# Six hi buffers and six raw slots instead of four and eight, and five chunks of the convolution's input split

## The chip, the cores and the metric

The kernel runs on all 8 cores of one Trainium2 chip. Every core holds the whole program and computes 64 of the 512 rows of the output, with no exchange between the cores. The time is device microseconds of the slowest core. All numbers of a trace below are of core 1, the slowest in the profiled execution, unless another core is named.

## The reference

Two layers over x (512 x 1024). Each normalizes x, projects it with one input matrix, runs a token mixer beside a cross-attention into 256 memory rows, projects both out, adds to x, and then runs a SwiGLU of hidden width 2816. Layer 0's mixer is a gated linear recurrence, layer 1's a convolution module:

```
u = a * sigmoid(gate)                   # a, gate: halves of hn @ b_w_in
y = causal depthwise conv (31 taps) + dw_b
yn = layernorm(y); m_out = silu(yn)
x = x + concat(m_out, x_out) @ w_out
hn = rmsnorm(x, norm_ffn_g)
x = x + (silu(gu[:, :F]) * gu[:, F:]) @ ffn_w_down
```

## The kernel before

The weights are laid out on the host in 114 chunks of 128 partitions x 2048 f32 (1 MB), in the order in which they are used: `i, q, fz, xq0, kv0, g, keys1a, out0, keys1b, gu0` (22 chunks), `down0` (11), `vals1a, conv` (6), `conv3` (2), `xq1` (2), `vals1b, out1` (6), `gu1` (22), `down1` (11). conv+2 means the third chunk of `conv`. Only vals1b is fetched out of that order: after conv+1 and ahead of conv+2 (`FETCHES`).

SyncE issues one transfer per chunk, in order, into a ring of raw slots: `RAW` = 8 slots, and ten more that lie in places which other tensors leave free for a time (`raw_more`; `ADDED` names the chunk with which each comes in, and `fetch` has its extra wait). `fetch(n)` waits until the chunk that last held the slot is used (`BEFORE[n]`), so in gate/up of layer 0 it waits for the chunk twelve places back.

A chunk is used in one of two ways. Split: ACT writes a float32r copy, the hi part, into one of `HI` = 4 buffers (`hi`, line 547), then DVE writes raw minus hi over the raw slot, the lo part (`lo`, line 907). TensorE multiplies with float32r matmuls, three for each f32 product with full rows (`exact`, lines 1340 to 1342: hi x hi, lo x hi, hi x lo) and two where both parts of the rows stand side by side (`both`, lines 1346 and 1347). Unsplit (`WHOLE`): TensorE multiplies the raw chunk in plain f32 (`whole_rows`, line 1674, in the convolution's input; four matmuls, each recorded as two). `hi(n)` waits for the landing of the chunk and for TensorE to be done with the split chunk `HI` places back.

ACT and DVE each run one program in an order written out by hand. In most stages they split the chunk three places (`AHEAD` = 3) ahead of the one that TensorE uses. In layer 0's down this is the loop over `c` in `range(NB - 2)`, nine steps, which takes down0+3 to down0+10 and vals1a. Then follows layer 1's start. ACT: table load, hi(conv+1), squares of x, hi parts of the normalized unit (`hn1H`, line 750), root, hi(conv+2), hi(vals1b). DVE: wait for down0's end, the residual add of x (`renew`, line 1136), lo(conv+1), norm_gain (line 932), lo parts of the unit (`hn1L`, line 1174), lo(conv+2), lo(vals1b). TensorE: first half of vals1a, transposes of x (`turn(MIX1)`, waits for the add), second half of vals1a, then the convolution's input: conv+0 unsplit, conv+1 and conv+2 split, the others unsplit. `split_rows` also waits for `hn1L`, `whole_rows` does not.

Beside the convolution's input DVE adds the bias and the root (`glu`, line 1185), ACT takes the sigmoid (line 763), DVE multiplies (`urow`, line 1192), TensorE transposes (`unit_turn`, line 1660), ACT copies (`ub`, line 757), and ACT, DVE and GpSimd multiply the taps (ACT at line 769), which DVE sums. `c_sum` counts those sums; some fetches of gu1 wait for them.

In the first layer `query` (Silu) and `query_row` stand on ACT behind hi(fz+2), then hi(fz+3) and the first sigmoid of f; DVE makes `nkd` of it (line 1040), which TensorE transposes at line 1462.

Of the kernel before, what the change touches and what calls it, by code (L numbers as in the profile page):

```python
# [37 lines left out]
NB = FH // 256  # L38
# [25 lines left out]
FIRST, STORE = {}, []  # L64
for _name, _n, _at in USES:
    FIRST[_name] = len(STORE)
    STORE += range(_at, _at + _n)
RAW, HI = 8, 4


WHOLE = [FIRST["conv"]] + list(range(FIRST["conv"] + 3, FIRST["xq1"] + 2)) + [FIRST["out1"], FIRST["out1"] + 1, FIRST["gu1"] + 1, FIRST["down1"] + 3]
SPLIT = [n for n in range(NCH) if n not in WHOLE]
PLACE = {n: i for i, n in enumerate(SPLIT)}

# [3 lines left out]
VALUE_SLOT = RAW + 9  # L78
AT_VALUE = FIRST["xq0"]
AT_STATE = FIRST["g"] + 1  # L80
AT_OUT = FIRST["gu0"] + 3
AT_REST = FIRST["gu0"] + 9
ROWS_END = FIRST["conv"] + 2
AT_ROW0 = FIRST["conv"] + 21
AT_BIAS = FIRST["conv"] + 17
AT_MEM = FIRST["conv"] + 23
AT_ROW2 = FIRST["conv"] + 20
AT_ROW1 = FIRST["conv"] + 22
AT_KEY = FIRST["conv"] + 26
ADDED = {AT_VALUE: VALUE_SLOT, AT_STATE: MIX_SLOT, AT_STATE + 1: ROW_SLOTS[0], AT_STATE + 2: ROW_SLOTS[1], AT_OUT: ROW_SLOTS[2],  # L90
         AT_REST: REST_SLOT, AT_ROW0: ROW_SLOTS[0], AT_BIAS: BIAS_SLOT, AT_MEM: MEM_SLOTS[0], AT_MEM + 1: MEM_SLOTS[1],
         AT_ROW2: ROW_SLOTS[2], AT_ROW1: ROW_SLOTS[1], AT_KEY: KEY_SLOT}

# [3 lines left out]
for _n in FETCHES:  # L97
# [4 lines left out]
    else:  # L102
        _slot = _held.pop(0)
        while _slot == MIX_SLOT or _slot == VALUE_SLOT and _n > FIRST["out0"] + 1 or _slot in ROW_SLOTS and ROWS_END <= _n < AT_ROW0:
            _slot = _held.pop(0)
# [3 lines left out]
BEFORE = [max([m for m in range(n) if SLOT[m] == SLOT[n]], default=None) for n in range(NCH)]  # L109
HELD = [sum(SLOT[m] == SLOT[n] for m in range(n + 1)) for n in range(NCH)]  # L110
AHEAD = 3
WARM_UP = 11
KEEP_WARM = 7
KEEP_UP = 2
# [23 lines left out]
def build():  # L138
# [9 lines left out]
    with ExitStack() as ctx:  # L148
# [167 lines left out]
        CONV = [FIRST["conv"], FIRST["conv"] + 2, FIRST["conv"] + 4, FIRST["conv3"]]  # L316
# [94 lines left out]
        def _(sp):  # L411
            def fetch(n):
# [6 lines left out]
                if n == AT_STATE:  # L419

                    sp.wait_ge(st_acc, NH)
                if n == AT_OUT:

                    sp.wait_ge(o_acc, 1)
                if n == AT_REST:

                    sp.wait_ge(chunk_done, FIRST["out0"] + 6)
                if n == AT_ROW0:

                    sp.wait_ge(c_sum, SUMMED[6])  # L430
                if n == AT_BIAS:

                    sp.wait_ge(c_glu, 4)
                if n == AT_MEM:

                    sp.wait_ge(chunk_done, FIRST["vals1b"] + 1)
                if n == AT_ROW2:

                    sp.wait_ge(c_sum, SUMMED[4])
                if n == AT_ROW1:  # L440

                    sp.wait_ge(c_sum, SUMMED[7])
                if n == AT_KEY:

# [94 lines left out]
        def _(act):  # L539
            A = nc.scalar.activation  # L540

            def hi(n):
                i = PLACE[n]
                act.wait_ge(landed[SLOT[n]], 16 * HELD[n])
                if i >= HI:
                    act.wait_ge(chunk_done, SPLIT[i - HI] + 1)
                A(wH[:, i % HI, :], raw_slots[SLOT[n]], ACT.Copy).then_inc(hi_ready, 1)  # L547

            def ahead(n):
                if n in PLACE and PLACE[n] + AHEAD < len(SPLIT):  # L550
                    hi(SPLIT[PLACE[n] + AHEAD])

# [12 lines left out]
            def root(u):  # L565
                act.wait_ge(n_ms, u + 1)
                A(sm(RT, u), sm(MS, u), ACT.Sqrt).then_inc(n_root, 1)
# [34 lines left out]
            def table_for(func):  # L602

                A(sm(spare[0]), sm(ONE), func)
                spare[0] += 1
# [110 lines left out]
            def hidden_hi(j):  # L716
                act.wait_ge(act_tr[0], j + 1)
                A(actH[:, 2 * j:2 * j + 2, :], ps[:, 4 + j % 2, 0:256].rearrange("p (k t) -> p k t", t=P),
                  ACT.Copy).then_inc(act_hi[0], 1)
# [17 lines left out]
                if j:  # L737
                    hidden_hi(j - 1)
            for c in range(NB - 2):
                ahead(FIRST["down0"] + c)  # L740
                if c == 2:
                    hidden_hi(NB - 1)

            table_for(ACT.Sqrt)
            hi(FIRST["conv"] + 1)
            square(MIX1)
            for half in range(2):
                ks = slice(4 * half, 4 * half + 4)
                act.wait_ge(n_gain, 2 * MIX1 + half + 1)
                A(hn1H[:, ks, :], hn1[:, ks, :], ACT.Copy).then_inc(unit_hi, 1)  # L750
            root(MIX1)
            hi(FIRST["conv"] + 2)
            hi(FIRST["vals1b"])

            def unit_copy(j):
# [135 lines left out]
        def _(dve):  # L891
# [8 lines left out]
            def lo(n):  # L900
                i = PLACE[n]
                dve.wait_ge(hi_ready, i + 1)
                if n == FIRST["i"]:
                    dve.wait_ge(own_done, 1)
                if n == FIRST["i"] + 1:
                    dve.wait_ge(v_acc, 1)
                V.tensor_tensor(lo_slots[SLOT[n]], raw_slots[SLOT[n]], wH[:, i % HI, :].bitcast(F32), ALU.subtract).then_inc(lo_ready, 1)  # L907

            def ahead(n):
                if n in PLACE and PLACE[n] + AHEAD < len(SPLIT):  # L910
                    lo(SPLIT[PLACE[n] + AHEAD])

# [247 lines left out]
                if j:  # L1160
                    hidden_lo(j - 1)
            for c in range(NB - 2):
                ahead(FIRST["down0"] + c)
                if c == 2:
                    hidden_lo(NB - 1)
            dve.wait_ge(chunk_done, FIRST["vals1a"])
            renew(6)
            lo(FIRST["conv"] + 1)
            norm_gain(MIX1)
            mean(MIX1)  # L1170
            for half in range(2):
                ks = slice(4 * half, 4 * half + 4)
                dve.wait_ge(unit_hi, half + 1)
                V.tensor_tensor(hn1L[:, ks, :], hn1[:, ks, :], hn1H[:, ks, :].bitcast(F32), ALU.subtract).then_inc(unit_lo, 1)
            lo(FIRST["conv"] + 2)
            lo(FIRST["vals1b"])

            dve.wait_ge(in_rows1, 16)
# [151 lines left out]
        def _(pe):  # L1330
# [97 lines left out]
            def warm_up(times):  # L1428

                for i in range(times):  # L1430
                    mm(ps[:, 0, 0:P], ident[:, :], ident[:, :], start=True, stop=True)

            warm_up(WARM_UP)
            turn(0)
# [39 lines left out]
            for c in range(4):  # L1474
                n = FIRST["fz"] + c
# [193 lines left out]
            def whole_rows(n, c, bank, first=0, last=4):  # L1669

                pe.wait_ge(landed[SLOT[n]], 16 * HELD[n])
                for kk in range(first, last):
                    k = 4 * c + kk
                    ins = mm(ps[:, bank, :], hn1[:, k, :], whole(n, kk), start=(k == 0), stop=(k == KT - 1))  # L1674
                if last == 4:
                    ins.then_inc(chunk_done, 1)

            def split_rows(n, c, bank):

                pe.wait_ge(unit_lo, c + 1)  # L1680
                for kk in range(4):
                    ready(n, kk)
                    k = 4 * c + kk
                    ins = exact(ps[:, bank, :], (hn1H[:, k, :], hn1L[:, k, :]), part(n, kk), k == 0, k == KT - 1)
                ins.then_inc(chunk_done, 1)

            whole_rows(CONV[0], 0, 0)
            split_rows(CONV[0] + 1, 1, 0)
            split_rows(CONV[1], 0, 1)
            unit_turn(0)  # L1690
            whole_rows(CONV[1] + 1, 1, 1)
            pe.wait_ge(c_glu, 1)
            whole_rows(CONV[2], 0, 0)
            unit_turn(1)
            whole_rows(CONV[2] + 1, 1, 0)
            pe.wait_ge(c_glu, 2)
# [125 lines left out]
            for j in range(NB):  # L1822
                if j >= 4:
                    pe.wait_ge(r_gu, j - 3)
                for c in range(2):
                    n = FIRST["gu1"] + 2 * j + c
# [119 lines left out]
```

## Time and profile before

| | us |
|---|---|
| median of the runs shown | 499.8 |
| lowest and highest of the 3 runs | 480.6, 500.18 |
| profiled execution, its own time | 483.33 |
| its span (core 1) | 481.8 |
| spans of the other cores | 477.4 to 479.3 |

| engine | busy us | share of the span |
|---|---|---|
| TensorE matmul | 464.7 | 96% |
| DVE | 368.9 | 77% |
| ACT | 319.6 | 66% |
| GpSimd | 22.9 | 5% |
| DMA queue of SyncE | | 78% of 16 engines |

The shares are means over stages with different limits. A chain of waits follows the work back from the last instruction; the slices and windows show a stretch for itself; a timeline shows an engine's instructions, and in brackets the idle time ahead of one and what ended it. For a transfer the profile tells the issue, on SyncE, and the time from issue to landing.

### The profile page before, as it was taken

How to read it: one execution, taken by the hardware profiler on the slowest of the kernel's cores; microseconds unless marked ns; L12 is line 12 of the kernel's file. 1: busy time of each engine (PE TensorE's matmuls, PEld its weight loads, DVE VectorE, ACT ScalarE, POOL GpSimd, SP SyncE). 2: the span in 40 equal slices, each digit the busy share in tenths (PEclk: the TensorE clock that was granted, in tenths of full speed). 3: DMA queues.
4: the chain of work that ended last, by engine and by line, in shares of the span. 5: the costliest groups of instructions: out<-in, count | busy, mean ns of one | idle time of the engine just before them, and what ended most of it. 6: DMA issues, size and time to landing. Idle time of an engine off the chain costs nothing.

```text
span 481.8 us, 6880 instructions; the slowest of 8 cores (477.4 to 481.8 us)
## 1 busy us (share of the span) xinstructions
PE 464.7 (96%) x2274; PEld 367.9 (76%) x2274; DVE 368.9 (77%) x370; ACT 319.6 (66%) x416; POOL 22.9 (5%) x36
## 2 busy tenths in 40 slices
PE   6899999999999999999999999999999999999994
PEld 6388888888899899988788888876458557877772
DVE  2479875755585687877899998766787977999983
ACT  3636358632434447838987777756997878998952
POOL 0004500000000000000000000000240000000001
PEclk9899999999999999999999999999999999999998
DMA  7999169520079852489999999999999999999911
GB/s 211 320 325 326 56 187 313 199 88 0 1 234 307 333 176 87 176 263 324 347 326 333 345 335 343 338 341 337 339 333 336 333 345 335 333 338 344 353 51 22
DMA packets 17827, 125.68 MB, mean 261 GB/s; under 512 B 1976, under 2 KB 2112, under 8 KB 2944
## 3 DMA queue, kind: packets, MB, share of 16 engines
q1 hardware_dynamic: 17792, 125.24, 78.0%
q8 instruction: 19, 0.31, 0.3%
q14 instruction: 16, 0.13, 0.1%
HBM read 124.97 MB, written 0.26 MB: 260 GB/s over the span
## 4 chain that ended last, share of the span: by engine, by line
PE 78%; issue 7%; ACT 7%; DVE 4%; DMA 3%; SPq 0%; DVEq 0%; ACTq 0%
PE ps L1340 17%; PE ps L1342 16%; PE ps L1341 16%; PE ps L1674 6%; ACT wH L547 4%; DMA raw<-weights 3%; PE ps L1346 3%; PE ps L1513 3%; PE ps L1347 2%; PE ps L1769 2%; PE ps L1360 1%; PE ps L1411 1%; PE ps L1469 1%; PE ps L1415 1%; PE ps L1421 1%
## 5 line engine op out<-in xcount | busy, mean ns | idle before, releaser
L907 DVE TENSOR_TENSOR wL<-raw,wH 128x2048 fp32r<-128x2048 f32 x68 | 154.9, 2291 | 16.2 <-ACT wH L547 10.6
L547 ACT ACTIVATE wH<-raw 128x2048 fp32r<-128x2048 f32 x68 | 129.7, 1917 | 19.7 <-PE ps L1342 12.0
L907 DVE TENSOR_TENSOR lo_more<-raw_more,wH 128x2048 fp32r<-128x2048 f32 x34 | 77.7, 2291 | 7.0 <-ACT wH L547 6.9
L547 ACT ACTIVATE wH<-raw_more 128x2048 fp32r<-128x2048 f32 x34 | 64.8, 1914 | 3.7 <-PE ps L1342 2.4
L1340 PE MATMUL ps<-wH,hfH 128*128 128x512 f32 x88 | 35.4, 402 | 0.3 <-DVE lo_more L907 0.3
L1346 PE MATMUL ps<-wH,hf 128*128 128x512 f32 x84 | 34.4, 409 | 1.0 <-DVE hf L939 0.3
L1341 PE MATMUL ps<-wH,hfL 128*128 128x512 f32 x88 | 34.4, 391 | 0.0
L1340 PE MATMUL ps<-wH,hnH 128*128 128x512 f32 x72 | 28.9, 401 | 0.1
L1341 PE MATMUL ps<-wH,hnL 128*128 128x512 f32 x72 | 28.0, 389 | 0.0
L1340 PE MATMUL ps<-hnH,wH 128*128 128x512 f32 x64 | 25.6, 400 | 0.0
L1342 PE MATMUL ps<-hnL,wH 128*128 128x512 f32 x64 | 25.0, 391 | 0.0
L1341 PE MATMUL ps<-hnH,wL 128*128 128x512 f32 x64 | 24.9, 389 | 0.0
L1674 PE MATMUL ps<-raw,hn 128*128 128x512 f32 x56 | 24.9, 592 | 0.0
L662 ACT ACTIVATE sig<-ps,cst_sb 128x512 f32<-128x512 f32 x8 | 5.5, 691 | 25.5 <-PE ps L1342 25.5
L1342 PE MATMUL ps<-wL,hfH 128*128 128x512 f32 x56 | 21.9, 391 | 0.0
L1342 PE MATMUL ps<-wL,hnH 128*128 128x512 f32 x56 | 21.8, 390 | 0.0
L1346 PEld LDWEIGHTS ps<-wH,hf 128*128 128x128 f32 x84 | 15.8, 188 | 7.0 <-issue 4.2
L1340 PEld LDWEIGHTS ps<-wH,hfH 128*128 128x128 f32 x88 | 16.5, 188 | 4.4 <-issue 1.3
L1674 PEld LDWEIGHTS ps<-raw,hn 128*128 128x128 f32 x56 | 10.4, 190 | 11.6 <-issue 11.5
L1341 PEld LDWEIGHTS ps<-wH,hfL 128*128 128x128 f32 x88 | 16.6, 188 | 3.1
L1347 PE MATMUL ps<-lo_more,hf 128*128 128x512 f32 x48 | 18.8, 392 | 0.0
L1340 PE MATMUL ps<-memH,wH 128*128 128x256 f32 x64 | 18.3, 286 | 0.0
(307 smaller groups left out, 1023.5 us busy)
## 6 DMA issues: line engine op xcount, KB each, us to landing
raw<-weights SPq DMA_DIRECT2D x78, 1024.0 KB, 16.6
raw_more<-weights SPq DMA_DIRECT2D x36, 1024.0 KB, 16.9
bias_rows<-rows SPq DMA_DIRECT2D x2, 1024.0 KB, 15.0
xrow<-xw SPq DMA_DIRECT2D x3, 512.0 KB, 14.7
mrow<-mem SPq DMA_DIRECT2D x1, 1024.0 KB, 25.9
x<-xw SPq DMA_DIRECT2D x1, 512.0 KB, 4.8
out<-res SPq DMA_DIRECT2D x1, 256.0 KB, 3.0
cst_sb<-cst SPq DMA_DIRECT2D x1, 182.5 KB, 5.9
```

The lines of the kernel that those rows point to most:

```text
L547: A(wH[:, i % HI, :], raw_slots[SLOT[n]], ACT.Copy).then_inc(hi_ready, 1)
L662: A(sig[:, h % 2, :], ps[:, h % 2, :], ACT.Sigmoid, bias=c1("fz", h)).then_inc(z_sig, 1)
L907: V.tensor_tensor(lo_slots[SLOT[n]], raw_slots[SLOT[n]], wH[:, i % HI, :].bitcast(F32), ALU.subtract).then_inc(lo_ready, 1)
L1340: mm(to, a[0], b[0], start=start, stop=False)
L1341: mm(to, a[1], b[0], start=False, stop=False)
L1342: return mm(to, a[0], b[1], start=False, stop=stop)
L1346: mm(to, a, b[0], start=start, stop=False)
L1347: return mm(to, a, b[1], start=False, stop=stop)
L1360: ins = nc.tensor.transpose(ps[:, 6 + g % 2, k * P:(k + 1) * P], scaled(u)[:, (4 * half + k) * P:(4 * half + k + 1) * P], ident[:, :])
L1513: ins = mm(ps[:, 6 + lv % 2, h * OWN:(h + 1) * OWN].rearrange("p (n l) -> p n l", l=L), kb[:, h, :], later, start=True, stop=True)
L1674: ins = mm(ps[:, bank, :], hn1[:, k, :], whole(n, kk), start=(k == 0), stop=(k == KT - 1))
L1769: ins = mm(ps[:, 6 + b, :], xo1[:, 2 * c + kk, :], whole(n, 2 * kk + b), start=(c == 0 and kk == 0), stop=False)
```

## The change

Two buffers of 8 KB per partition move from the raw ring to the hi parts: `RAW` 8 to 6, `HI` 4 to 6. In gate/up of layer 0 a fetch then waits for the chunk ten places back, in the convolution's input six. The chunks at which the added slots come in move two places forward, and with them their extra waits on SyncE. conv+0, conv+3 and conv+4 are split as well. Layer 0's down takes twelve splits in its nine steps: at c = 4, 6 and 8 one more than before, so that conv+0, conv+1 and conv+2 come in it too; conv+3, conv+4 and vals1b then stand where conv+1, conv+2 and vals1b stood.

```diff
-RAW, HI = 8, 4
-WHOLE = [FIRST["conv"]] + list(range(FIRST["conv"] + 3, FIRST["xq1"] + 2)) + [...]
+RAW, HI = 6, 6
+WHOLE = list(range(FIRST["conv"] + 5, FIRST["xq1"] + 2)) + [...]
-AT_OUT = FIRST["gu0"] + 3
-AT_REST = FIRST["gu0"] + 9
+AT_OUT = FIRST["gu0"] + 1
+AT_REST = FIRST["gu0"] + 7
...
+FURTHER = (4, 6, 8)
+DOWN_SPLITS = [[SPLIT[PLACE[FIRST["down0"]] + AHEAD + i] for i in range(c + sum(e < c for e in FURTHER), c + 1 + sum(e <= c for e in FURTHER))]
+               for c in range(NB - 2)]
...
             for c in range(NB - 2):
-                ahead(FIRST["down0"] + c)
+                for n in DOWN_SPLITS[c]:
+                    hi(n)
...
-            hi(FIRST["conv"] + 1)
+            hi(FIRST["conv"] + 3)
             square(MIX1)
...
-            hi(FIRST["conv"] + 2)
+            hi(FIRST["conv"] + 4)
             hi(FIRST["vals1b"])
...
             for c in range(NB - 2):
-                ahead(FIRST["down0"] + c)
+                for n in DOWN_SPLITS[c]:
+                    lo(n)
...
             renew(6)
-            lo(FIRST["conv"] + 1)
+            lo(FIRST["conv"] + 3)
...
-            lo(FIRST["conv"] + 2)
+            lo(FIRST["conv"] + 4)
...
-            whole_rows(CONV[0], 0, 0)
+            split_rows(CONV[0], 0, 0)
             split_rows(CONV[0] + 1, 1, 0)
             split_rows(CONV[1], 0, 1)
             unit_turn(0)
-            whole_rows(CONV[1] + 1, 1, 1)
+            split_rows(CONV[1] + 1, 1, 1)
             pe.wait_ge(c_glu, 1)
-            whole_rows(CONV[2], 0, 0)
+            split_rows(CONV[2], 0, 0)
```

The starts of the seven added slots of layer 1 (`AT_ROW0`, `AT_BIAS`, `AT_MEM`, `AT_ROW2`, `AT_ROW1`, `AT_KEY`) are each two chunks earlier too.

## Rows read from the trace of the kernel before

**Rows 1.** The page: head, and the DMA engines' busy tenths in 40 slices.
```profile
span 481.8 us, 6880 instructions; the slowest of 8 cores (477.4 to 481.8 us)
...
DMA  7999169520079852489999999999999999999911
```

**Rows 2.** Matmuls of line 1340 in 285.4 to 316: ns min/median/max, first and last start.
```profile
L1340 PE MATMUL ps<-wH,actH x44: 389/389/483, 285.5 to 315.1; 128*128 128x512 f32 x44
```

**Rows 3.** Chain of waits: start us, us, what.
```profile
88.12 0.52 PE ps L1462 x3
...
322.33 3.43 PE ps L1674 x8
...
372.16 8.80 PE ps L1769 x16
```

**Rows 4.** The page's groups: busy us, mean ns | idle before and its releaser.
```profile
L907 DVE TENSOR_TENSOR wL<-raw,wH 128x2048 fp32r<-128x2048 f32 x68 | 154.9, 2291 | 16.2 <-ACT wH L547 10.6
L547 ACT ACTIVATE wH<-raw 128x2048 fp32r<-128x2048 f32 x68 | 129.7, 1917 | 19.7 <-PE ps L1342 12.0
```

**Rows 5.** Windows: length; busy PE, PEld, DVE, ACT, POOL; granted clock; DMA share, GB/s.
```profile
201.00:206.00 5.00, 5.00 (x23) 4.13 (x23) 4.76 (x4) 3.85 (x2) 0.00 (x0) 1.00 0.00 0
206.00:207.00 1.00, 1.00 (x6) 0.82 (x5) 1.00 (x1) 0.49 (x1) 0.00 (x0) 1.00 0.76 229
215.00:315.00 100.00, 98.95 (x468) 81.46 (x467) 86.39 (x63) 78.53 (x66) 0.00 (x0) 1.00 1.00 336
372.00:376.00 4.00, 3.84 (x5) 1.63 (x6) 3.24 (x7) 2.89 (x7) 0.00 (x0) 0.57 1.00 334
...
458.00:463.00 5.00, 5.00 (x19) 3.29 (x18) 4.37 (x2) 0.73 (x1) 0.00 (x0) 1.00 0.23 98
```

**Rows 6.** ACT's timeline: start, us, line, op, tiles, count, idle before and its releaser.
```profile
77.80 0.62 ACT L577 ACTIVATE qrow<-ps 128x512 f32<-128x512 f32 x1
...
312.20 1.92 ACT L547 ACTIVATE wH<-raw 128x2048 fp32r<-128x2048 f32 x1 [0.86 <-DMA raw<-weights]
...
331.54 0.39 ACT L757 ACTIVATE ub<-ps 128x256 f32<-128x256 f32 x1 [1.67 <-PE ps L1660]
...
342.99 0.42 ACT L763 ACTIVATE glu<-glu 128x256 f32<-128x256 f32 x1 [0.38 <-DVE glu L1185]
...
352.80 0.39 ACT L757 ACTIVATE ub<-ps 128x256 f32<-128x256 f32 x1 [0.32 <-PE ps L1660]
...
462.27 1.92 ACT L547 ACTIVATE wH<-raw 128x2048 fp32r<-128x2048 f32 x1 [4.56 <-PE ps L1347]
```

**Rows 7.** The fetch of conv+2 (window 305.1 to 305.3): issue, and time to landing.
```profile
L446 SPq DMA_DIRECT2D raw<-weights x1: 328/328/328, 305.2 to 305.2; - x1
...
DMA to landing us min/median/max: 13.0/13.0/13.0
```

**Rows 8.** DVE's timeline, columns as in rows 6.
```profile
87.31 0.56 DVE L1040 SCALAR_TENSOR_TENSOR nkd<-sig,run 128x384 f32<-128x384 f32 x1
...
316.08 1.29 DVE L1136 TENSOR_TENSOR x<-ps,x 128x512 f32<-128x512 f32 x2 [3.86 <-PE ps L1342]
317.29 2.28 DVE L907 TENSOR_TENSOR wL<-raw,wH 128x2048 fp32r<-128x2048 f32 x1
...
321.03 0.69 DVE L1174 TENSOR_TENSOR hn1L<-hn,hn1H 128x512 fp32r<-128x512 f32 x1
...
328.61 0.75 DVE L1185 SCALAR_TENSOR_TENSOR glu<-ps,small,bias_rows 128x512 f32<-128x512 f32 x1 [0.34 <-PE ps L1342]
```

**Rows 9.** SyncE's timeline: issue of the second bias rows.
```profile
203.80 0.33 SPq L468 DMA_DIRECT2D bias_rows<-rows  x1
```

**Rows 10.** Core 7: the add of x in 310 to 320; the fetch of conv+2.
```profile
L1136 DVE TENSOR_TENSOR x<-ps,x x2: 681/686/692, 313.6 to 314.2; 128x512 f32<-128x512 f32 x2
...
L446 SPq DMA_DIRECT2D raw<-weights x1: 327/327/327, 302.7 to 302.7; - x1
...
DMA to landing us min/median/max: 14.4/14.4/14.4
```

More of the change, by code:

```diff
@@ L67 @@
     STORE += range(_at, _at + _n)
-RAW, HI = 8, 4
-WHOLE = [FIRST["conv"]] + list(range(FIRST["conv"] + 3, FIRST["xq1"] + 2)) + [FIRST["out1"], FIRST["out1"] + 1, FIRST["gu1"] + 1, FIRST["down1"] + 3]
+RAW, HI = 6, 6
+WHOLE = list(range(FIRST["conv"] + 5, FIRST["xq1"] + 2)) + [FIRST["out1"], FIRST["out1"] + 1, FIRST["gu1"] + 1, FIRST["down1"] + 3]
 SPLIT = [n for n in range(NCH) if n not in WHOLE]
@@ L80 @@
 AT_STATE = FIRST["g"] + 1
-AT_OUT = FIRST["gu0"] + 3
-AT_REST = FIRST["gu0"] + 9
+AT_OUT = FIRST["gu0"] + 1
+AT_REST = FIRST["gu0"] + 7
 ROWS_END = FIRST["conv"] + 2
[L84 to L89, printed above, removed]
+AT_ROW0 = FIRST["conv"] + 19
+AT_BIAS = FIRST["conv"] + 15
+AT_MEM = FIRST["conv"] + 21
+AT_ROW2 = FIRST["conv"] + 18
+AT_ROW1 = FIRST["conv"] + 20
+AT_KEY = FIRST["conv"] + 24
 ADDED = {AT_VALUE: VALUE_SLOT, AT_STATE: MIX_SLOT, AT_STATE + 1: ROW_SLOTS[0], AT_STATE + 2: ROW_SLOTS[1], AT_OUT: ROW_SLOTS[2],
```

## The prediction

> **What bounds the kernel now.** I read the page's slices first [rows 1]: the DMA row stands at 9 from a little after 200 us to 460, so in the second half there are two things that can set the pace, the engines and the stream of weights. Then the pace of each per chunk (1 MB of weights). The TensorE takes a split chunk as twelve matmuls: in layer 0's down 44 first-of-three matmuls start between 285.5 and 315.1 us [rows 2], that is 29.6 / 43 / 3 = 0.229 us each, 2.75 us a chunk. An unsplit f32 chunk costs 3.43 us, as 8 records do in the chain of waits [rows 3]. ACT needs 1.92 us for a chunk's hi part and DVE 2.29 us for its lo part [rows 4]. The stream moves 336 GB/s from 215 to 315 us [rows 5], 1.049 MB / 336 = 3.12 us a chunk. So here the weights are the slowest of the four, and the kernel lives on chunks fetched ahead; that stock is smallest around 312 us, where ACT waits for a landing for the first time, after a long stretch of waits for TensorE (at 312.20 [rows 6]). From there to 357 us the chain of waits is TensorE alone, from x's turn through the convolution's input.
>
> **The change, part by part.**
>
> *Three chunks split instead of unsplit.* conv+0, conv+3 and conv+4: 3 x (3.43 - 2.75) = 2.1 us less of TensorE on the path. Each costs 1.92 us of ACT and 2.29 us of DVE more. These are put into layer 0's down, nine steps of 2.75 us: DVE makes 12 lo parts there instead of 9, 27.5 us of about 30. As work that fits. As a wait it does not, and this is the main step.
>
> *What ACT and DVE wait for before they reach the residual add.* The last step asks for conv+1 and conv+2, on both engines, ahead of everything else in their programs. On DVE the add of x (line 1136) is queued behind lo(conv+2); on ACT the squares are queued behind hi(conv+2) and then behind hi(conv+3). conv+2 is fetched after vals1b; before, it is issued at 305.2 and lands 13.0 us later, at 318.2 [rows 7], while DVE starts the add at 316.08 [rows 8]. In that order: hi 318.2 to 320.2, lo to 322.5, the add (1.29 us) to 323.8 instead of 317.4. An earlier request can't help: it now waits for down0+5, whose end is 285.5 + 6 x 2.75 = 302.0 against 305.2, and what counts is its place in a stream that doesn't pause. Then lo(conv+3), which takes the place of lo(conv+1) at 317.29 [rows 8]: its chunk lands one place later (318.2 + 3.1 = 321.3), hi to 323.3, lo behind the add from 323.8 to 326.1 instead of 319.57. norm_gain, hi and lo of the unit (2.2 us to the end of the first lo, 321.03 + 0.69 against 319.57 [rows 8]) give the first hn1L at 328.3. conv+0 used to read hn1 unsplit and started at 322.33 [rows 3]; now it waits for hn1L, at about 328.4: 6.1 us later. TensorE stands idle meanwhile: it has only half of vals1a to do, and the turn of x needs the add.
>
> *From there to the taps.* Two of the split chunks come before the first unit's turn or beside it. glu(0) on DVE is behind lo(conv+4) and lo(vals1b): with hi(conv+4) at 328.2 to 330.1, the two end at 330.1 + 4.6 = 334.7, where glu(0) stood at 328.61 before [rows 8]. 0.75 for it, 0.42 for the sigmoid, half a us for the product and the handovers make 2.0: the turn is at 336.7, so ub's first copy goes from 331.54 [rows 6] to about 337.2, +5.7. TensorE alone would regain more (+6.1 - 2.1 = +4.0), but then ACT is the longer one: from 332 to 358 it works on taps with only 0.38 and 0.32 us of idle (at 342.99 and 352.80 [rows 6]), so it keeps 5.7 - 0.7 = 5.0 us, and DVE's sums and the softmax wait for its taps. **+5.0 us**, bounds 4.0 (TensorE alone) and 6.1.
>
> *Six ring slots instead of eight.* In gate/up each fetch waits for the chunk ten places back, not twelve. That costs nothing while the stream is saturated, as it is from 206 on (at conv+2 a transfer still takes 13.0 us from issue to landing, four chunks [rows 7]). It costs once, before: the DMA engines are idle from 201 to 206 [rows 5], since gu0+2 and gu0+3 have been fetched by then and the second bias rows go out at 203.80 [rows 9], their data from 206.2, 2.4 us after the issue. With six slots those two chunks wait for out0+0 and out0+1: the bias rows' issue waits for out0+1 as well, so 203.7 for the second and, a split chunk earlier, 201.0 for the first. gu0+2 then flows 203.4 to 206.5, gu0+3 to 209.7, and the bias rows begin at 209.7 instead of 206.2. The whole stream is 3.4 us late from there on and, being saturated, hands it to conv+2's landing and so to the add. **+3.4 us.** Bounds: 2 us if the two start sooner, 6.2 us (two chunks) if none of the idle time takes them. Until about 310 the delay lies in the stock of landed chunks: ACT's idle time before its hi parts was mostly for TensorE [rows 4], that is for one of four buffers, and with six it waits for that no more.
> [...]
>
> *The same in the first 90 us.* fz+2 and fz+3 wait for q+0 and q+1, not i+2 and i+3: two chunks of TensorE, 5.5 us, later. They had some of that in hand; my estimate is that fz+2 lands about 3 us after the time at which ACT took it. q's Silu, the second q row (77.80 [rows 6]) and the first sigmoid come behind it, the sigmoid about 1 us late with hi(fz+3). DVE's nkd ends at 87.87 and TensorE takes it at 88.12 [rows 3, 8], so little is in hand: **+0.6 us**, bounds 0 and 3.
>
> *Clock.* After some 8 us without a matmul TensorE's clock will fall to its lower level. In 372 to 376 the granted clock is 0.57 (1.2 GHz part of the time) after thin work [rows 5]; there 16 records took 8.80 us where 2 x 3.43 = 6.86 is the price at 2.4 GHz [rows 3], 1.9 us lost. Here 1.3 us of that lies under the wait for hn1L. **+0.4**, bounds 0 and 1.9. The Trainium skill ("TensorE: Matmul & The Clock Gate", Part 1: The HAM clock gate) says that the throttled state is the default and activity releases it; taken at its word every core pays the full price here, an estimated 1.5 us more than my sum if nothing covers it.
>
> *Fetches from conv+5 on.* They wait for vals1a, conv+0 and so on, six chunks back. The stream runs dry at about 328 and is then paced by TensorE, but a chunk is used six chunks (17 us or more) after its place comes free, and 13.0 us is the price of a transfer with others ahead of it, so nothing. SP's other waits (for c_sum, c_glu and vals1b) come two chunks earlier in order and hold gu1+1 to gu1+3, which are used 20 us later. In gate/up 1 DVE is full and its program unchanged. At the end six hi buffers take away ACT's 4.56 us wait for TensorE [rows 6], but TensorE works through without a gap there, so 0.1 at most.
>
> *Other cores.* On core 7 the add starts at 313.6 and conv+2 lands at 302.7 + 14.4 = 317.1 [rows 10]: 3.5 us apart, not 2.1. It pays 1.4 us more than core 1 and ended 2.5 us before it; the slowest of eight will be a little worse than core 1 by itself. **+0.3.**
>
> **Sum.** 5.0 + 3.4 + 0.6 + 0.4 + 0.3 = +9.7 us on 483.3, the profiled execution's own time (span 481.8 [rows 1] and 1.5 around it): **493.0 us**, 2.0% more. The median of the three runs shown is 499.8, with one at 480.6 and one at 500.2; the profile is of the lower kind, and the same 9.7 us on the median are 509.5.
>
> **Rivals.**
> 1. *The stream is not late.* If the two chunks find room in the idle stretch, conv+2 lands as before and only the order costs: 5.0 + 0.6 + 0.4 = 6.0, 489.3 us. For it: 5 us of idle DMA; against: they may not be issued before 201.0.
> 2. *Faster or level, the other side.* The landing of conv+2 is not waited for, and only the cheaper matmuls are left: -2.1, 481.2 us. This decides if conv+2 lands before 316.08 - 4.3 = 311.8. The rows have it at 318.2; that is 6.4 us less over the 34 chunks since 206, 0.19 us a chunk below its 3.12.
> 3. *The weights set the end as well.* The stream starts anew at about 330 and must then deliver the last chunk in time. Now it runs out in 458 to 463 (98 GB/s of 336 [rows 5]: at 459.5, 2 us more to the landing), and the last hi starts at 462.27 + 2 x 1.9 = 466.1 [rows 6]: 4.5 us in hand. If the fetches, paced by c_sum and TensorE, lose three chunks against the engines, 9.4 - 4.5 = 4.9 us come on top: 497.9 us.
>
> **How the numbers follow.** Forecast 0.74 (its own range 488 to 499), rival 1 0.12, rival 2 0.04, rival 3 0.10. About 2% is what a measurement of this kernel can tell from no change, and the forecast lies on that line: of its 0.74 I give 0.43 to over 2%. With rival 3: slower 0.53. Within 2%: 0.31 + 0.12 + 0.01 = 0.44. Faster: 0.03, though no case reaches it by a price of its own. The range must also take in that the three runs shown lie 19.6 us apart with one program: 486 (rival 1 less 3) to 512 (509.5 and 2.5 for the clock and the bounds).
>
> **What would show it.** In the profile after: ACT's hi of conv+2 ended by a DMA landing, not by TensorE; DVE's add of x starting 5 to 10 us after down0's last matmul instead of at once; an idle stretch of some 8 us on TensorE ahead of x's turn, with a lower clock behind it; the bias rows landing 3 us later; split chunks at 2.75 us in the convolution. Wrong would be: the add within 1 us of down0's end, or conv+2 landing no later than 318 with the stall above 7 us.

## The result, and the profile after

| | before | after |
|---|---|---|
| median of the runs | 490.58 us (4 runs, 480.6 to 500.18) | 510.19 us (4 runs, 490.67 to 525.03) |
| profiled execution, its own time | 483.33 | 490.67 |
| its slowest span | 481.8 (core 1) | 489.1 (core 4) |
| median span of its eight cores | 478.06 | 486.85 |

The kernel is slower. In the executions that can be compared the ratio is 1.0191, with a 95% interval of 1.0134 to 1.0248, so the loss is certain, and whether it is over 2% is not. The medians mix in executions in which the cores of a die ran at a lower clock and took 20 us and more longer; where a span is compared below, it is the median over all cores of all executions of a kernel whose mean granted clock was above 0.96.

The profile after is of core 4, as are its rows unless another core is named. Its page, the head, the slices and the groups of the splits:

```profile
span 489.1 us, 6922 instructions; the slowest of 8 cores (485.0 to 489.1 us)
...
PE   6999999999999999999999999839999999999994
...
PEclk9999999999999999999999999959999999999998
DMA  7995099222397435799999999946999999999951
...
L912 DVE TENSOR_TENSOR wL<-raw,wH 128x2048 fp32r<-128x2048 f32 x63 | 143.4, 2289 | 16.2 <-ACT wH L551 15.7
L551 ACT ACTIVATE wH<-raw 128x2048 fp32r<-128x2048 f32 x63 | 119.6, 1913 | 15.2 <-DMA raw<-weights 14.6
...
L551 ACT ACTIVATE wH<-raw_more 128x2048 fp32r<-128x2048 f32 x42 | 79.9, 1915 | 14.6 <-DMA raw_more<-weights 14.6
```

Two slices out of 40 are new, the 27th and the 28th (318 to 342 us): TensorE falls to 3 tenths, its clock to 5, the DMA engines to 4 and 6, where they had stood at 9 [rows 1]. And ACT's hi parts are no longer held up by TensorE [rows 4] but by landings. DVE's timeline through the first of the two slices:

```profile
316.33 2.29 DVE L912 TENSOR_TENSOR wL<-raw,wH 128x2048 fp32r<-128x2048 f32 x1 [0.72 <-ACT wH L551]
323.14 2.29 DVE L912 TENSOR_TENSOR lo_more<-raw_more,wH 128x2048 fp32r<-128x2048 f32 x1 [4.52 <-ACT wH L551]
325.36 1.28 DVE L1141 TENSOR_TENSOR x<-ps,x 128x512 f32<-128x512 f32 x2
326.55 2.28 DVE L912 TENSOR_TENSOR wL<-raw,wH 128x2048 fp32r<-128x2048 f32 x1
...
338.51 0.75 DVE L1191 SCALAR_TENSOR_TENSOR glu<-ps,small,bias_rows 128x512 f32<-128x512 f32 x1 [1.15 <-PE ps L1348]
```

The row at 323.14 is lo(conv+2). The add of x stands right behind it, with no idle time of its own; before, it waited for TensorE alone [rows 8]. What lo(conv+2) waits for is on ACT, and what ACT waits for is the landing, in ACT's timeline and in the fetch itself:

```profile
314.31 1.92 ACT L551 ACTIVATE wH<-raw 128x2048 fp32r<-128x2048 f32 x1 [1.10 <-DMA raw<-weights]
321.13 1.91 ACT L551 ACTIVATE wH<-raw_more 128x2048 fp32r<-128x2048 f32 x1 [4.90 <-DMA raw_more<-weights]
```
```profile
L450 SPq DMA_DIRECT2D raw_more<-weights x1: 327/327/327, 300.3 to 300.3; - x1
...
DMA to landing us min/median/max: 20.7/20.7/20.7
```

The fetch is issued 2.6 us sooner than on this core before (302.8) and lands 4.6 us later (316.4 then): most of the 20.7 us, as of core 1's 13.0 us [rows 7], is the wait for the transfers ahead of it, and the earlier issue gained nothing. TensorE, meanwhile:

```profile
326.30 1.94 PE L1366 MATMUL ps<-ident,x 128*128 128x128 f32 x8 [9.80 <-DVE x L1141]
327.89 0.78 PE L1346 MATMUL ps<-wH,memH 128*128 128x512 f32 x1
...
332.78 0.40 PE L1346 MATMUL ps<-wH,hn1H 128*128 128x512 f32 x1
```

And the windows of core 4, with the columns of [rows 5]:

```profile
201.00:206.00 5.00, 5.00 (x23) 4.14 (x23) 5.00 (x4) 5.00 (x3) 0.00 (x0) 1.00 0.95 311
...
320.00:325.00 5.00, 0.00 (x0) 0.00 (x0) 1.85 (x1) 3.84 (x4) 0.00 (x0) 0.50 0.59 223
325.00:330.00 5.00, 3.70 (x13) 3.35 (x14) 5.00 (x7) 3.02 (x4) 0.00 (x0) 0.50 0.02 8
330.00:335.00 5.00, 5.00 (x18) 3.97 (x18) 3.74 (x6) 4.60 (x6) 0.31 (x1) 0.77 0.07 11
...
458.00:463.00 5.00, 4.84 (x25) 3.63 (x24) 5.00 (x6) 2.94 (x4) 0.00 (x0) 1.00 1.00 342
```

From 325 to 335 the DMA engines of core 4 carry next to nothing. The ring is full: conv+4 lands at 326.6, and the next fetch, that of conv+5, needs the slot of vals1a, whose second half TensorE takes only behind the turn of x, to 332.9. SyncE issues it right then:

```profile
333.02 0.33 SPq L450 DMA_DIRECT2D raw<-weights  x1
```

On the other cores the stream thins out as well: from 320 to 335 the eight cores carry 81 to 175 GB/s where 336 is the pace, a loss of 7 to 11 us. At 458 to 463 the DMA engines still run at full rate where they had run out before [rows 5]; the last chunk lands at 471.4 instead of 461.3 (medians), 10.1 us later.

The steps of the work on all eight cores, each read in the timeline of its core, as medians:

| us | before | after | later by |
|---|---|---|---|
| second bias rows land | 207.8 | 212.0 | 4.2 |
| conv+2 lands | 316.4 | 319.0 | 2.6 |
| down0's last matmul ends | 313.44 | 313.19 | -0.25 |
| the add of x starts | 313.56 | 323.37 | 9.8 |
| conv+0 starts | 319.64 | 329.79 | 10.15 |
| first unit's turn | 328.53 | 338.02 | 9.5 |
| second unit's turn | 335.62 | 343.74 | 8.1 |
| sixth of the eight sums of the taps starts (row 4, filled by ACT) | 355.94 | 364.07 | 8.1 |
| last matmul of down1 ends | 469.51 | 478.26 | 8.75 |
| end | 478.06 | 486.85 | 8.8 |

So the change loses 9.8 us in one place, ahead of the add (the wait behind down0's end has a median of 9.6), and 0.35 more by conv+0, gets 2.0 back by the second unit's turn, and loses some 0.7 again at the end.

### The profile page after: what moved, and what is told of

Read it like the earlier page. It is cut to its first block, busy times and chain, and to the rows that moved or that the text cites. A ratio compares the mean times of both kernels' runs of the same rounds, so it can differ in the third digit from the quotient of the medians.

```text
span 489.1 us, 6922 instructions; the slowest of 8 cores (485.0 to 489.1 us)
## 1 busy us (share of the span) xinstructions
PE 463.7 (95%) x2286; PEld 372.2 (76%) x2286; DVE 375.3 (77%) x373; ACT 323.1 (66%) x419; POOL 22.8 (5%) x36
## 4 chain that ended last, share of the span: by engine, by line
PE 69%; DMA 9%; issue 8%; ACT 8%; DVE 5%; SPq 0%; DVEq 0%; ACTq 0%
PE ps L1346 15%; PE ps L1348 14%; PE ps L1347 14%; ACT wH L551 5%; DMA raw<-weights 4%; DMA raw_more<-weights 4%; PE ps L1680 4%; PE ps L1519 2%; PE ps L1352 2%; PE ps L1353 2%; PE ps L1775 1%; PE ps L1366 1%; DVE wL L912 1%; PE ps L1417 1%; PE ps L1475 1%
## 5 line engine op out<-in xcount | busy, mean ns | idle before, releaser
L912 DVE TENSOR_TENSOR wL<-raw,wH 128x2048 fp32r<-128x2048 f32 x63 | 143.4, 2289 | 16.2 <-ACT wH L551 15.7
L551 ACT ACTIVATE wH<-raw 128x2048 fp32r<-128x2048 f32 x63 | 119.6, 1913 | 15.2 <-DMA raw<-weights 14.6
L912 DVE TENSOR_TENSOR lo_more<-raw_more,wH 128x2048 fp32r<-128x2048 f32 x42 | 95.6, 2287 | 14.8 <-ACT wH L551 14.6
L551 ACT ACTIVATE wH<-raw_more 128x2048 fp32r<-128x2048 f32 x42 | 79.9, 1915 | 14.6 <-DMA raw_more<-weights 14.6
L1353 PE MATMUL ps<-lo_more,hf 128*128 128x512 f32 x52 | 20.4, 392 | 0.0
L1348 PE MATMUL ps<-wL,hfH 128*128 128x512 f32 x48 | 18.8, 391 | 0.0
L1348 PE MATMUL ps<-memL,wH 128*128 128x256 f32 x64 | 18.1, 283 | 0.0
L1346 PE MATMUL ps<-wH,actH 128*128 128x512 f32 x44 | 17.3, 393 | 0.0
## 6 DMA issues: line engine op xcount, KB each, us to landing
raw<-weights SPq DMA_DIRECT2D x70, 1024.0 KB, 13.7
```

The source lines that it names most:

```text
L1346: mm(to, a[0], b[0], start=start, stop=False)
L1348: return mm(to, a[0], b[1], start=False, stop=stop)
L1353: return mm(to, a, b[1], start=False, stop=stop)
```

## The experiments

Median spans, in the sense given above, with the number of core spans in brackets. The kernel before was run beside each group: 478.05 (48) beside ring66, split84, order66 and fetch5, 477.75 (50) beside behind66, warm, fetch3 and conv0, 478.9 (10) beside first84 and the second run of conv0, 478.05 (46) beside first66_b. The changed kernel has 487.25 (32), from its own runs alone. The column on the add gives the median of the cores named in the text, of all eight where none are named.

| kernel | median span, us | add of x behind down0's end, us |
|---|---|---|
| ring66: before, six and six | 479.05 (34) | 0.1 |
| split84: after, eight and four | 495.9 (30) | 5.5 |
| order66: after, conv+2 split behind the norm | 484.5 (24) | 3.1 |
| fetch5: after, vals1b fetched behind conv+4 | 484.15 (44) | 6.3 |
| fetch3: after, vals1b fetched behind conv+2 | 487.0 (30) | 6.7 |
| behind66: after, down0 with ten splits, not twelve | 479.25 (38) | 0.1 to 1.9 |
| warm: after, matmuls in the gap | 486.55 (28) | 10.2 |
| first84: before, the order alone | 483.3 (6) | 4.0, 6.0 |
| first66_b: the order, six and six | 488.95 (48) | 9.9 |
| conv0: before, conv+0 split | 477.3 (34) | 0.1 |

**The smaller ring alone.** The kernel before with `RAW, HI = 6, 6` and the starts of the added slots that go with it.

> The kernel before with the buffers of the change alone: six hi buffers, six raw slots, the added slots' places two chunks earlier; no chunk more is split and no order is changed. Measured for before and after: the median of the eight cores' spans is 478.1 and 486.9 us. Theory (the loss is a wait for conv+2's landing ahead of the add of x; the ring only makes the stream late by 3 us): here nothing ahead of the add waits for conv+2, so the 3 us stay in the stock of landed chunks: the add starts within 0.2 us of down0's end, median span 478 to 479, ratio to before 1.000 to 1.003, though the bias rows start 3 us later and conv+2 lands 3 us later than before. Rival (two slots less cost their time wherever the order): +3.4 us, 481.5, ratio 1.007, or more.

On cores 0 to 3 conv+2 lands at 317.4 to 319.4 (before, the same cores: 312.6 to 318.1) and nothing ahead of the add waits for it: the add stands 0.1 us behind down0's end. The span is 479.05 against 478.05, by spans alone, as no ratio was measured. The ring makes the stream late, and that alone costs about 1 us; the rival's 3.4 are out.

**The order alone.** In the kernel before:

```diff
             hi(FIRST["conv"] + 1)
+            hi(FIRST["conv"] + 2)
             square(MIX1)
...
             root(MIX1)
-            hi(FIRST["conv"] + 2)
...
+            lo(FIRST["conv"] + 1)
+            lo(FIRST["conv"] + 2)
             dve.wait_ge(chunk_done, FIRST["vals1a"])
             renew(6)
-            lo(FIRST["conv"] + 1)
```

> The kernel before, its ring of eight, its four hi buffers, its order of fetches and its unsplit chunks, with the order alone changed: the hi and lo parts of conv+1 and conv+2 stand ahead of the squares on ACT and ahead of the add of x on DVE. Theory (the order alone costs what the prediction gave it, 5.0 us): conv+2 lands at a median of 316.4 us, hi and lo make 4.2, so the add starts at about 320.7, 7.2 us after down0's end; the norm then has no lo part of conv+1 ahead of it and conv+0, unsplit, does not wait for hn1L, so conv+0 starts at 320.7 + 3.8 = 324.5 instead of 319.6; median span 478.0 + 4.9 = 482.9 +- 0.8. Rival (the order does not hurt without the smaller ring, since conv+2 would then land in time): the add starts within 1 us of down0's end and the median span is 478 to 479.

Cores 0 and 1 alone are read here, as no other had a mean granted clock above 0.96. DVE's timeline on core 1, where conv+2 landed at 316.34:

```profile
318.50 2.29 DVE L907 TENSOR_TENSOR wL<-raw,wH 128x2048 fp32r<-128x2048 f32 x1 [3.46 <-ACT wH L547]
320.70 1.28 DVE L1136 TENSOR_TENSOR x<-ps,x 128x512 f32<-128x512 f32 x2
```

On both cores the add starts 4.4 us after the landing (312.91 to 317.3 on core 0), hi and lo one behind the other, and so 4.0 and 6.0 us after down0's end. The median of the two cores' six spans is 483.3 against 478.9 for the kernel before beside it: +4.4. The order hurts on the old ring too; the rival falls. The wait is less than the 7.2 expected from medians. Core 0 accounts for it: there conv+2 lands early in this kernel as in the one before (312.9 and 312.6, where the median before is 316.4).

**Order and ring together.** The same edit on six and six.

> The same order on six hi buffers and six raw slots. The difference of this kernel to the one with eight and four is what the smaller ring costs once the landing of conv+2 is waited for. Prediction's term: 3.4 us, so median span 486.3. Theory from the run with the smaller ring alone, where conv+2 landed at 317.4 to 319.3 on four cores against a median of 316.4 before: 2 us, so the add's wait is 9.2 and the median span 484.9, and up to 0.6 more if the stream that stands still behind a full ring is late at the end of down1. Rival (the ring costs nothing): median span 482.9.

> The kernel before with conv+1's and conv+2's hi and lo parts ahead of the add of x, on six hi buffers and six raw slots, once more, since the first time the clock was lower from 332 us on. The same order on eight slots and four buffers made the add wait 4.0 and 6.0 us on the two cores that had a full clock to there, with a median span of 483.3 us. If the smaller ring costs what the prediction gave it (3.4 us): the add waits 8.4 us and the median span is 486.7 us. If 2 us: 7.0 and 485.3. If nothing: 5.0 and 483.3. The first time the wait was 7.9 to 11.0 us on four cores, median 9.6, so I expect 9 +- 1 and a median span of 486.5 to 488.

The first time every core had a stretch at a granted clock of 0.81, cores 0, 1, 6 and 7 from 332 to 334 us on; only the wait ahead of it can be read on these four: 7.9 to 11.0 us. The second time, on cores 0 to 5, core 4's DVE:

```profile
319.87 2.29 DVE L907 TENSOR_TENSOR lo_more<-raw_more,wH 128x2048 fp32r<-128x2048 f32 x1 [3.56 <-ACT wH L547]
322.08 1.28 DVE L1136 TENSOR_TENSOR x<-ps,x 128x512 f32<-128x512 f32 x2
```

The wait is 9.2 to 10.5 us and the span 488.95 against 478.05, +10.9, a little over the 488 expected at most. So the ring costs 1.0 us by itself and more on top of the order. How much more is known only roughly: on cores 0 and 1 it is 4.7 in the wait (9.7 less 5.0), and 10.9 less 4.4 makes 6.5 in the spans, but the 5.0 and the 4.4 rest on these two cores. In ring66 conv+2 landed, counted from down0's end, 4.8 and 3.2 us later than before on cores 0 and 1 and only 1.8 and 2.2 later on cores 2 and 3; by the medians of the landing it is 2.6. The two parts don't simply add up: a late landing costs its delay only where something waits for it. The 10.9 against the changed kernel's 9.2 (487.25 - 478.05) leaves 1.7 for the three split chunks, near the 2.1 of their matmuls.

**Ten splits in layer 0's down instead of twelve.** In the changed kernel `DOWN_SPLITS[-1].clear()`, which takes the last step's two out; the expectation calls the rest nine, but conv+0's stays ahead of the add as the tenth. hi(conv+1) stands ahead of the squares and lo(conv+1) behind the add, as before the change; vals1b, conv+2, conv+3 and conv+4 follow behind the norm.

> The changed kernel, six hi buffers and six raw slots and all split chunks kept, but layer 0's down does nine splits again: DVE makes the add of x right behind down0, as the kernel before did, lo(conv+1) stands behind the add, and conv+2 to conv+4 are split later. Theory (the whole loss is the wait for conv+2's landing that stands ahead of the add): the add starts 0.1 us after down0's end on every core, where the changed kernel has a median of 9.6; the median span of the cores comes back by 8.8 us, from 486.9 to 478 +- 1, the time to about 481, ratio to the kernel before 0.998 to 1.002. Rival (the ring of six or the three split chunks cost something of their own that the stall hides): the add is in time, but the median span stays at 480 or more.

The wait is gone on four cores, as on core 0:

```profile
313.13 1.29 DVE L1146 TENSOR_TENSOR x<-ps,x 128x512 f32<-128x512 f32 x2 [1.68 <-PE ps L1355]
314.34 2.28 DVE L917 TENSOR_TENSOR wL<-raw,wH 128x2048 fp32r<-128x2048 f32 x1
```

The span comes back to 479.25, 8.0 of 9.2 us, where 478 +- 1 was expected. On cores 3, 4, 6 and 7 the add is still 0.8 to 1.9 us late, and by the same mechanism: lo(conv+0) stands ahead of it. Core 3, where conv+0's hi waits 1.74 us for its landing:

```profile
313.20 2.29 DVE L917 TENSOR_TENSOR wL<-raw,wH 128x2048 fp32r<-128x2048 f32 x1 [1.37 <-ACT wH L554]
315.41 1.28 DVE L1146 TENSOR_TENSOR x<-ps,x 128x512 f32<-128x512 f32 x2
```

The rival holds in part too: from the add to the sixth sum of the taps it takes 42.4 us, as before the change, where the changed kernel takes 40.9. With conv+2 to conv+4 split beside the convolution's input nothing of the cheaper matmuls is left; on core 0 TensorE waits 0.27 and 0.81 us for two of their lo parts.

**Conv+2 behind the norm.** In the changed kernel conv+1 alone stays in the last step, and conv+2 and conv+3 are split behind the first unit's lo parts.

> The kernel after with one piece moved: hi and lo of conv+2 taken out of down0's last step and put, with conv+3, behind the normalization of x, in front of conv+4. Theory: the add of x starts within 0.2 us of down0's end (not 9.6) and the convolution's input starts at about 320, as before. But glu(0) is then behind four lo parts on DVE, about 332.5 us at the earliest, so the first unit's turn comes at about 334.6 (before 328.5, after 338.0), and ACT's taps keep some 5 us of that: median span 482 to 484. Rival (the add is the whole loss, DVE's queue ahead of glu(0) is nothing): 478.1 - 2.1 = 476 us.

The span came out near the 482 to 484 expected (483.95 in the profile, 484.5 over all), but not by the path that I gave, so that is luck: the add is 3.1 us late (median) and not 0.2. On core 4, where it is 4.9:

```profile
316.87 2.29 DVE L914 TENSOR_TENSOR wL<-raw,wH 128x2048 fp32r<-128x2048 f32 x1 [1.24 <-ACT wH L552]
319.07 1.28 DVE L1143 TENSOR_TENSOR x<-ps,x 128x512 f32<-128x512 f32 x2
```

That lo is conv+1's. With the smaller ring conv+1 lands at 311.4 to 314.7, and 4.4 us later, when its splits are done, down0 has already ended (313.2 to 314.6). Ratio to before 1.0138, interval 1.0109 to 1.0168.

**Conv+2's place in the stream.** In the changed kernel the one line

```diff
-FETCHES.insert(FIRST["conv"] + 2, FETCHES.pop(FIRST["vals1b"]))
+FETCHES.insert(FIRST["conv"] + 5, FETCHES.pop(FIRST["vals1b"]))
```

> The kernel after with one transfer moved: vals1b is fetched behind conv+4 instead of ahead of conv+2, so conv+2, conv+3 and conv+4 land one chunk (3.1 us) earlier. No engine's program changes. Theory: the stall ahead of the add goes from 9.6 to 6.5 us, median span 486.9 - 3.1 = 483.8 us. Rival (ACT and DVE are late by their work, not by the landing): no change, 486.9 us.

and with `+ 3` in place of `+ 5`, so that only conv+2 is fetched sooner:

> The changed kernel with the first half of vals1b fetched behind conv+2 instead of ahead of it: conv+2 lands one chunk, some 3 us, sooner, conv+3 and all later chunks as in the changed kernel. Theory (both landings hold the start of layer 1: conv+2's holds the add, conv+3's holds ACT's squares and DVE's norm behind its split): the add's wait falls from 9.6 to 6.3 us, but conv+0's start moves by less than 1 us, since hi(conv+3) and lo(conv+3) stand ahead of the norm; median span 486.0 to 486.6. Rival (only the add counts): conv+0 starts 3 us sooner and the median span is 483.8, as with the first half of vals1b fetched behind conv+4.

With vals1b behind conv+4, the wait is 6.3 us instead of 9.6 and the span 484.15, close to the 483.8 expected; ratio 1.0136, interval 1.0116 to 1.0156. One chunk's place is worth 3.1 us. With vals1b behind conv+2 alone, the add waits 6.7 us (median), nearly as in fetch5. Core 4, on which it waits 4.2:

```profile
317.62 1.28 DVE L1141 TENSOR_TENSOR x<-ps,x 128x512 f32<-128x512 f32 x2
321.67 2.29 DVE L912 TENSOR_TENSOR wL<-raw,wH 128x2048 fp32r<-128x2048 f32 x1 [2.76 <-ACT wH L551]
323.88 1.28 DVE L937 TENSOR_TENSOR hn<-ps,cst_sb 128x512 f32<-128x512 f32 x2
```

but the norm stands behind lo(conv+3), and that waits 2.76 us for its own late landing. Conv+0 starts 0.6 us earlier than in the changed kernel and the span is 487.0 against 487.25. Two landings hold the start of layer 1, one behind the other, and the rival falls: moving the first alone gains next to nothing (0.25 us in the spans).

**The ring of eight under the new order.** The changed kernel with `RAW, HI = 8, 4`.

> The kernel after with the buffers of before: four hi buffers, eight raw slots; the five chunks split and the new order stay. Theory: the wait for conv+2 stays, but the stream is not late: the add starts 6.3 to 7 us after down0's end instead of 9.6 (median of the cores), median span 486.9 - 3.3 = 483.6, ratio to before 1.011. Rival (the order needs six hi buffers; with four, ACT is held by TensorE and it gets worse): 487 or more. Rival (the ring alone is the loss): 478 or less.

A miss: 495.9, ratio 1.0409, interval 1.0378 to 1.0439. ACT on core 4:

```profile
319.23 0.20 ACT L608 ACTIVATE small<-small 128x1 f32<-128x1 f32 x1
326.59 1.91 ACT L551 ACTIVATE wH<-raw 128x2048 fp32r<-128x2048 f32 x1 [7.16 <-PE ps L1348]
328.40 1.04 ACT L567 ACTIVATE junk<-x 128x1024 f32<-128x1024 f32 x1
```

The wait for the landing is shorter, 5.5 us where 6.3 to 7 was expected. But hi(conv+3) now needs the buffer of the chunk four places back, vals1a, whose second half TensorE takes only behind the turn of x, that is behind the add; the squares stand behind hi(conv+3). With four hi buffers this order adds a wait of its own, so this run doesn't tell the ring from the order; that is why the order was tried in the kernel before.

**The clock.** In the changed kernel, ahead of `turn(MIX1)` on TensorE:

```diff
+            for _ in range(40):
+                mm(ps[:, 0, 0:P], ident[:, :], ident[:, :], start=True, stop=True)
```

> The changed kernel with 40 more matmuls of 128 columns on TensorE, between the first half of vals1a and the turn of x, in the stretch in which it stood idle; nothing reads what they write. Theory (the clock is a cost of its own, beside the wait): the granted clock stays at 1.00 from 318 to 335 on every core and the matmuls behind the wait take 3.6 us instead of 6.5 on core 4: the median span falls by 0.4 to 1.2 us, from 486.9 to 485.7 to 486.5. Rival (the lower clock lies wholly under the waits for hn1L and the splits): the clock is at 1.00 and the median span is unchanged within 0.3 us.

Windows of core 4:

```profile
315.00:320.00 5.00, 5.00 (x44) 4.88 (x43) 1.84 (x1) 0.82 (x1) 0.00 (x0) 1.00 1.01 347
320.00:325.00 5.00, 5.00 (x48) 4.99 (x47) 3.74 (x4) 4.71 (x5) 0.00 (x0) 1.00 0.60 213
325.00:330.00 5.00, 3.87 (x21) 2.97 (x20) 4.70 (x7) 3.19 (x6) 0.31 (x1) 1.00 0.12 20
```

The clock stays at 1.00 on all eight cores through the gap. From the add to conv+0 it takes 6.12 us instead of 6.63, and to the sixth sum 40.4 instead of 40.9 (medians): the lower clock costs 0.5 there. Over all executions the median span is 486.55 against 487.25, 0.7 less and within what was expected. The profile taken doesn't show it (487.32 against 486.85): in it down0 ends 0.8 us later than in that of the changed kernel (313.99 against 313.19), and down1's matmuls take 26.4 us (median), in the changed kernel 26.0, before 25.5. So how much of the 0.5 reaches the end stays open. What waits in down1 shows on core 3 of the changed kernel, ACT first and then TensorE:

```profile
470.79 1.92 ACT L551 ACTIVATE wH<-raw_more 128x2048 fp32r<-128x2048 f32 x1 [0.79 <-DMA raw_more<-weights]
473.24 1.92 ACT L551 ACTIVATE wH<-raw_more 128x2048 fp32r<-128x2048 f32 x1 [0.53 <-PE ps L1353]
```
```profile
475.25 0.47 PE L1352 MATMUL ps<-wH,act 128*128 128x512 f32 x1 [0.35 <-DVE lo_more L912]
...
477.70 0.47 PE L1352 MATMUL ps<-wH,act 128*128 128x512 f32 x1 [0.35 <-DVE lo_more L912]
```

The last chunk's hi starts 0.14 us after its landing, at 473.10 (the profile puts the wait down to TensorE), and TensorE takes the chunk as soon as it can; two such gaps, each 0.74 us from start to start where 0.23 is the pace, make 1.0 us. With the stream 10.1 us later at its end and the engines 8.75, what the stream had in hand is used up.

**Conv+0 alone.** In the kernel before, conv+0 is split, its hi behind the last hi of layer 0's down and its lo ahead of the add, both into idle time.

> The kernel before, eight raw slots and four hi buffers, with one edit: conv+0 is split as well, its hi part and lo part in the idle time of ACT and DVE at the end of layer 0's down, ahead of the add of x. Theory (a split chunk saves TensorE 3.43 - 2.75 = 0.7 us where its splits lie in idle time and wait for no landing): the add starts 0.1 us after down0's end, the median span falls from 478.1 to 477.4, ratio 0.9985. Rival (conv+0 now waits for hn1L where the unsplit chunk did not, and ACT's taps are the longer engine from there to the end of the taps): the 0.7 us are lost again there, median span 478.1 to 478.6, ratio 1.000 to 1.001.

> The kernel before with conv+0 split in the idle time at the end of layer 0's down, once more, since the first time had too few runs that could be compared. Undisturbed cores had a median span of 477.3 there against 477.75 of the kernel before on the same chip. Theory: 0.4 us, ratio 0.999, upper end of the interval below 1.001. Rival: no difference, ratio 1.000.

The add stays 0.1 us behind down0's end, and from there to the sixth sum of the taps it takes 41.7 us instead of 42.4 on all eight cores: 0.7, what one chunk's matmuls save. The spans are 477.3 against 477.75 beside it, and 476.85 (6) against 478.9 (10) the second time. Neither time gave an interval, so that this version is better than both kernels, by about half a us, rests on the spans and on the trace, and isn't a measured ratio.

## Why the prediction was right or wrong

**The number: wrong.** The step that failed is the last line of the sum. The 9.7 us were put on 483.3, the time of one profiled execution, which gave "493.0 us, 2.0% more", and "the same 9.7 us on the median are 509.5" was set aside. Against the median of 499.8 shown, 493.0 reads as a kernel that became faster, and the runs went the other way, from 490.58 to 510.19. That 509.5 lies so near 510.19 is luck: with one run more the median of the kernel before fell by 9.2 us, to 490.58, and the medians are now 19.6 apart, of which the sum explains half.

Against the profiled execution it missed too, by 2.3 us (490.67), of which 0.9 is in the terms (9.7 against 8.8) and 1.5 in the base. Core 1, of which all terms were made, was 3.7 us above the median of its own execution: 2.5 of it were lost ahead of 316 us and most of the rest at the fall of the clock at 372 that I had read [rows 3, 5], which came on no core of the profile after. The slowest core after is only 2.3 above its median. The sign of the sum, its place and its size to within 1 us were right, the size in part because misses of its terms cancel, as the next paragraphs show; 1.0191 lies where the chances stood, on the line between same and slower.

**The order, +5.0.** The wait is as described, add behind lo(conv+2), lo behind hi, hi behind the landing. Its size was worked out on core 1, 6.3 us. Over the eight cores conv+2 landed, before the change, 3.0 us after down0's end, not 2.1, and with 4.2 for the splits that makes an estimated 7.2; run alone, on two cores, the order gave 4.0 and 6.0. The 0.3 for other cores stood for this and was a third of it. Behind the add I had ACT as the longer engine, which would keep 5.0 of 5.7. That step failed too: the turn of the first unit is 9.5 us late and the second's 8.1. Conv+3 and conv+4 save TensorE 1.4 between the two turns, conv+0 saves 0.7 before the first, and none of it is lost. The bound "4.0 (TensorE alone)" was nearer. The "27.5 us of about 30" of DVE compares twelve lo parts with all eleven chunks of layer 0's down; the nine steps are 24.8 us. Nothing hung on it here, as each lo part in the profile after waits for its hi.

**The ring, +3.4.** The mechanism holds: the bias rows land 4.2 us later, and on core 4 the DMA engines carry 311 GB/s from 201 to 206, where on the same core they had carried 147. At conv+2 2.6 us of the 4.2 were left. With the 7.2 for the order that is 9.8 for the wait, and 6.3 + 3.4 = 9.7 had been forecast: by this division one part was too small by 0.9 and the other too large by 0.8, and that the two cancel is luck. The sum of the two is measured, 9.6; the division is not, as the two-core run gives 5.0 and 4.7. Rivals 1 and 2 are out: the landing is late, and the wait is there on all eight cores.

The prediction named as a sign against itself a landing of conv+2 by 318 with a stall above 7 us. Cores 1, 5 and 7 show just that, 317.6 to 318.0 with 9.1 to 9.4 us. The sign was badly set: the 318 was core 1's, on which down0 had ended 2.5 us later than on the median core. On these three conv+2 lands 4.7 to 5.1 us behind down0's end, where before it had been 2.2 to 3.6.

**The first 90 us, +0.6: wrong.** The first decay turn (the row at 88.12 [rows 3]) is at 85.50 against 85.59 on the median core, and down0 ends 0.25 us sooner. The landing was sized about right: fz+2 lands at 73.3, 2.2 us after the time at which ACT took it before, and ACT starts its hi 2.4 us later (medians). The step that failed is the first sigmoid. ACT had stood idle ahead of its table load, waiting for TensorE, and that idle time takes the delay. On core 0, after and then before:

```profile
73.25 1.92 ACT L551 ACTIVATE wH<-raw 128x2048 fp32r<-128x2048 f32 x1 [1.29 <-DMA raw<-weights]
```
```profile
79.68 1.28 ACT L662 ACT_TABLE_LOAD   x1 [1.97 <-PE ps L1342]
```

There the sigmoid starts 0.3 us later (81.23 against 80.97), not about 1.

**The clock, +0.4.** 0.5 measured from the add to conv+0. The granted clock fell to 0.50, the level of 1.2 GHz, on all eight cores, at 318.3 to 320.7, and was back at 326.7 to 332.3. The Trainium skill ("TensorE: Matmul & The Clock Gate", Part 1: The HAM clock gate) says that the throttled state is the default and that activity releases it; the traces agree, since 40 matmuls that compute nothing kept the level up. Its price by that page had been put at an estimated 1.5 us more than the sum, and the runs show 0.5 at the median: there most of the slow matmuls lie under the wait for hn1L.

**The fetches behind conv+4 and the end, 0: too low.** "So nothing" left out that the stream stands still with TensorE. It loses 7 to 11 us at 320 to 335 and comes to the end with nothing in hand. Rival 3 named this; it asked for 4.9 us, and down1 took 0.45 longer on the median core and 1.1 on core 3 by its landings. It takes a part of a repair as well: in its profile fetch5 had gained 3.9 us at conv+0 and kept 3.0 in the span.

**The expectations of the runs.** Three failed on one oversight, that I looked at conv+2 alone: in order66 conv+1's landing takes its place, in behind66 conv+0's on four cores, and in split84 the buffer of vals1a does.

## What to carry to other kernels

Work that fits an engine's idle time by its sum can still cost its full latency, if it is put ahead of an instruction on the critical path and its input lands later than that instruction could start: compare landing plus split time with the start of what stands behind it, for each chunk that is moved forward, not for the last one alone. The Trainium skill ("DMA: Bandwidth & Descriptors", Rules for kernel authors) advises to issue a DMA early and to wait on its semaphore late; here the issue came 3 us earlier (median), but the instruction that waits was moved forward as well, and only the wait counted. And put the sum on the time that is asked for, and work it from the median core, not from the slowest of one execution.

## What was not expected of the hardware

A stall of 10 us on TensorE stops the stream of weights as well, since each slot is freed by a matmul: on core 4 the DMA engines carried 8 to 11 GB/s from 325 to 335, and the next fetch went out at 333.0, as TensorE was done with vals1a. A transfer issued 3.0 us sooner (299.7 against 302.7, medians) into a stream that runs at 336 GB/s landed 2.6 us later than before: the delay that the stream had taken 100 us earlier counted, and the issue didn't. And the lower clock, which the kernel before didn't have there, came on all eight cores and stayed for 6.8 to 13.7 us, at a price of only 0.5 us on the median core.
